# Router logits from the unnormalised residual, choice of experts ahead of the norm's scalings

**Profile.** One profiled execution on the slowest core, in us unless ns is written; L12 is line 12 of the kernel. 1 busy time (PEld: TensorE's weight loads), 2 busy tenths in 40 slices (PEclk: granted clock), 3 DMA queues, 4 the chain that ended last, 5 costly groups with the idle time before them and its releaser, 6 DMA issues. The chain is left out here.

```text
span 2164.8 us, 26493 instructions
## 1 busy us (share of the span) xinstructions
PE 2008.4 (93%) x10460; PEld 1148.1 (53%) x10460; DVE 763.7 (35%) x1673; ACT 405.7 (19%) x864; POOL 96.9 (4%) x92
## 2 busy tenths in 40 slices
PE   5999998897999999999799799999998999898999
PEld 2767885633334334333465433333333766577887
DVE  3367549334111111112456211111111698711411
ACT  2013322221011011011225211111111232421101
POOL 0000006000000000001000100000000000000000
PEclk8999999997999999999899899999999999798999
DMA  9731349123999999999632599999999623233240
GB/s 359 257 134 40 117 173 397 62 85 139 407 423 400 403 425 409 407 415 397 252 117 87 187 428 427 429 408 429 428 428 417 242 107 119 78 132 122 78 156 20
DMA packets 114669, 570.29 MB, mean 263 GB/s; under 512 B 6289, under 2 KB 20881, under 8 KB 89985
## 3 DMA queue, kind: packets, MB, share of 16 engines
q1 hardware_dynamic: 105440, 537.71, 62.2%
q0 software_dynamic: 6688, 25.65, 3.2%
q10 hardware_dynamic: 2432, 5.38, 0.6%
HBM read 560.20 MB, written 8.52 MB: 263 GB/s over the span
## 5 line engine op out<-in xcount | busy, mean ns | idle before, releaser
L604 PE MATMUL banks<-pages,weight_ring 128*128 128x256 f32 (+1 forms) x1664 | 377.6, 388 | 5.1 <-ACT pages L1732 1.6
L604 PEld LDWEIGHTS banks<-pages,weight_ring 128*128 128x128 f32 x1664 | 317.7, 192 | 65.8 <-issue 18.6
L2064 DVE TENSOR_TENSOR pages<-banks,pages 128x512 f32<-128x512 f32 (+3 forms) x231 | 137.9, 631 | 380.5 <-PE banks L992 178.0
L1085 PE MATMUL banks<-weight_ring,pages 128*64 128x512 f32 x964 | 217.5, 597 | 4.7 <-DMA weight_ring<-in_moe_w_gate 2.0
L1022 PE MATMUL banks<-weight_ring,pages 128*64 128x512 f32 x896 | 201.6, 602 | 8.5 <-issue 4.3
L1835 ACT ACTIVATE pages<-banks 128x512 f32<-128x512 f32 (+1 forms) x147 | 82.5, 572 | 670.5 <-PE banks L1022 127.4
L2064 DVE TENSOR_TENSOR pages<-pages 128x256 f32<-128x256 f32 (+10 forms) x270 | 171.3, 655 | 11.1 <-PE banks L840 3.8
L2064 DVE TENSOR_TENSOR pages<-pages,banks 128x512 f32<-128x512 f32 (+1 forms) x41 | 28.2, 688 | 400.6 <-PE banks L1085 175.6
L1085 PEld LDWEIGHTS banks<-weight_ring,pages 128*64 128x64 f32 x964 | 67.4, 137 | 147.8 <-issue 133.4
L1022 PEld LDWEIGHTS banks<-weight_ring,pages 128*64 128x64 f32 x896 | 63.9, 139 | 138.6 <-issue 132.0
L1707 ACT ACTIVATE pages<-banks 128x256 f32<-128x256 f32 (+2 forms) x172 | 67.9, 419 | 340.3 <-PE banks L604 220.7
(11 more groups left out here) (334 smaller groups left out, 2201.6 us busy)
## 6 DMA issues: line engine op xcount, KB each, us to landing
weight_ring<-in_moe_w_down SPq DMA_DIRECT2D x64, 2048.0 KB, 18.1
weight_ring<-in_moe_w_gate SPq DMA_DIRECT2D x62, 2048.0 KB, 17.2
weight_ring<-in_moe_w_up SPq DMA_DIRECT2D x62, 2048.0 KB, 18.7
weight_ring<-in_ada_w SPq DMA_DIRECT2D x24, 2048.0 KB, 19.5
weight_ring<-in_even_w_in SPq DMA_DIRECT2D x18, 2048.0 KB, 19.5
weight_ring<-in_odd_w_in SPq DMA_DIRECT2D x8, 2048.0 KB, 8.3
weight_ring<-in_odd_w_out SPq DMA_DIRECT2D x6, 2048.0 KB, 8.7
weight_ring<-in_odd_w_qkv SPq DMA_DIRECT2D x3, 2048.0 KB, 14.1
```

What stands on the lines that cost most here:

```text
L604: last = pe.matmul(b[:, 0:w], s[:, k, m * P:(m + 1) * P], src(k)[:, t0:t0 + w], start=(k == 0), stop=(k == nk - 1))
L1085: last = pe.matmul(to, xg[:, par, k, 64 * half:64 * half + 64], rows, start=(half == 0 and k == 0), stop=(half == 1 and k == 3))
L2064: return dve.tensor_tensor(out_, a, b, op)
```

**Starting point.**

| | before |
|---|---|
| time, median of 3 runs (lowest to highest) | 2168.53 us (2164.88 to 2169.53) |
| the profiled execution: its time, its span | 2166.65 us, 2164.8 us |
| busy share of the span: TensorE, VectorE, ScalarE, GpSimd | 93%, 35%, 19%, 4% |
| layer 0: norm sum ends, sigmoid ends, choice complete, rank products end | 476.1, 489.3, 495.2, 501.4 us |
| layer 0: token rows evacuated to HT, last of their stores lands | 493.2, about 498 us |
| layer 0: slots' token ids known, gathered rows land, transposed rows evacuated, number of passes known | 505.1, 510.2, 512.9, 513.6 us |
| layer 1: norm sum ends, sigmoid ends, choice complete, rank products end | 1206.7, 1216.5, 1221.8, 1224.1 us |
| layer 1: token rows evacuated to HT, slots selected, number of passes known, first expert product | 1218.5, 1226.0, 1226.7, 1232.8 us |

**Reference program.**

```python
h2 = rms_norm(x, norm_ffn_g[layer]) * (1.0 + sc2) + sh2          # sc2, sh2: one row per token set

def routed_moe(h2d, router_w, router_b, w_gate, w_up, w_down):
    aff = jax.nn.sigmoid(jnp.dot(h2d, router_w).astype(F32))
    sel = (aff + router_b.astype(F32)).reshape(n_tok, N_GROUPS, EXPERTS_PER_GROUP)
    group_score = jnp.sum(lax.top_k(sel, TOP_K)[0], axis=-1)
    grp = jnp.argmax(group_score, axis=-1)
    in_group = jnp.take_along_axis(sel, grp[:, None, None], axis=1)[:, 0]
    _, local = lax.top_k(in_group, TOP_K)
    expert = grp[:, None] * EXPERTS_PER_GROUP + local
    wts = jnp.take_along_axis(aff, expert, axis=1)
    wts = wts / jnp.sum(wts, axis=-1, keepdims=True)
    # ... each token goes through its two experts, the results are added by these weights
```

**Change tried.** The router's logits are now linear in the raw residual. With r the root's reciprocal of a token, g the norm's gain and c = shift x router weights, the logits are r (X . (g x router_w)) + c.

- `router_gains`: VectorE multiplies g into the router's columns, ahead of the last residual updates. TensorE takes the products of X with them between the norm's sum and the wait for the root.
- `router_c`: TensorE works out c (16 values for each token set) far ahead: for layer 0 in the seventh level of the first mixer's scan, for layer 1 in the norm and the projections of its mixer.
- Behind the root, TensorE turns the roots to token columns and folds the four partial products; only then comes the spread. VectorE multiplies the roots in and adds c, and ScalarE takes the sigmoid.
- The choice comes ahead of the scalings on VectorE. The scalings run by token set, first set 0, then set 1, and the turns to token rows and their evacuations come behind them, in the same order. On ScalarE the shifts come behind the sigmoid, and all evacuations of token rows behind all the shifts.
- The rank products and the counts become nt + 1 products of 16 (nt + 1) columns each, on a zero-padded copy of the choice (before: 14 products of 16 columns in layer 0, 5 in layer 1).
- The first slots are selected as soon as the ranks are known and the turn of the last set's first half has been made; the copy for the seventeenth column follows behind. The number of passes is worked out ahead of three of the four sorted tables, and the token ids are taken within the sort.
- The two small tables that the choice of layer 1 needs are loaded ahead of nine blocks of expert weights.

Also changed, and not shown below: the banks that the stage starts with, the places of three clears, and the order of one copy and one store in the ScalarE part of layer 0's experts of 96 rows.

```diff
+    def norm_order(n, w):
+
+        sets = range(w // NX)
+        return [(k, s) for s in sets for k in range(KT)] if n else [(k, s) for k in range(KT) for s in sets]
...
+        def router_shift(l):
+
+            job = ("rc", l)
+            b = open_job(job)
+            at = VEC["router_w"][0]
+            for k in range(KT):
+                last = pe.matmul(b[0:32, 0:2], small[:, at + 16 * k:at + 16 * k + 32], mod[:, l, 24 + k, 0:2],
+                                 start=(k == 0), stop=(k == KT - 1))
+            close_job(job, last)
+
+        def router_shift_rows(l):
+
+            wait_taken(pe, ("rc", l))
+            job = ("rcb", l)
+            b = open_job(job)
+            for s in range(2):
+                last = pe.matmul(b[:, 16 * s:16 * s + 16], S("tiny", 17 + s, 1)[0:32].broadcast_to([32, P]),
+                                 ident[0:32, 0:16], start=True, stop=True)
+            close_job(job, last)
+
+        def columns_sum(stage, squares, kt, w, weights=None, between=None, rooted=None):
...
+            if between:
+                between()
             pe.wait_ge(sem("norm_root"), 2 * NORMS.index(stage) + 2)
+            if rooted:
+                rooted()
...
+            if step == 9:
+                router_shift(0)
             if step == 11:
                 ada_fold(2, 12)
+        router_shift_rows(0)
...
-            columns_sum(f"norm_e{l}", pages(4, 4096).rearrange("p (k t) -> p k t", k=KT), KT, w)
-            job = ("router_part", l)
-            b = open_job(job)
-            at = VEC["router_w"][0]
-            for k in range(KT):
-                j = k % 4
-                pe.wait_ge(sem("norm_h"), norm_before(f"norm_e{l}") + (k + 1) * (nt // 2))
-                last = pe.matmul(b[32 * j:32 * j + 32, 0:w], small[:, at + 16 * k:at + 16 * k + 32], H[:, k, 0:w],
-                                 start=(k < 4), stop=(k >= 4), tile_position=(0, 32 * j))
-            close_job(job, last)
-
-            for t in range(nt):
-                for half in range(2):
-                    job = ("h_tok", l, t, half)
+
+            def router_products():
+
+                for s in range(nt // 2):
+                    job = ("router_part", l, s)
                     b = open_job(job)
-                    for k in range(4):
-                        last = pe.transpose(b[:, k * P:(k + 1) * P], H[:, 4 * half + k, t * P:(t + 1) * P], ident)
+                    for k in range(KT):
+                        j = k % 4
+                        wait_taken(pe, SOURCE[f"norm_e{l}"](k))
+                        last = pe.matmul(b[32 * j:32 * j + 32, 0:NX],
+                                         router_gains[:, 128 * s + 16 * k:128 * s + 16 * k + 32],
+                                         X[:, k, s * NX:(s + 1) * NX],
+                                         start=(k < 4), stop=(k >= 4), tile_position=(0, 32 * j))
                     close_job(job, last)
-                if t == 0:
-                    wait_taken(pe, ("router_part", l))
-                    job = ("router", l)
-                    b = open_job(job)
-                    for t2 in range(nt):
-                        last = pe.matmul(b[:, 16 * t2:16 * t2 + 16], router_part[:, t2 * P:(t2 + 1) * P],
-                                         S("fold", 0, 16), start=True, stop=True)
-                    close_job(job, last)
-
+
+            def token_roots():
+
+                job = ("tok", l)
+                b = open_job(job)
+                if nt == 4:
+                    last = pe.matmul(b[:, 0:4], RS, ident.rearrange("p (j c) -> p j c", c=32)[:, :, 0],
+                                     start=True, stop=True)
+                else:
+                    for a in range(2):
+                        last = pe.matmul(b[64 * a:64 * a + 64, 0:2], RS[:, 0:64],
+                                         ident.rearrange("p (t a c) -> p t a c", a=2, c=32)[:, :, a, 0],
+                                         start=True, stop=True)
+                close_job(job, last)
+                job = ("router", l)
+                b = open_job(job)
+                for t in range(nt):
+                    wait_taken(pe, ("router_part", l, t // 2))
+                    last = pe.matmul(b[:, 16 * t:16 * t + 16], router_part[:, t * P:(t + 1) * P],
+                                     S("fold", 0, 16), start=True, stop=True)
+                close_job(job, last)
+
+            columns_sum(f"norm_e{l}", pages(4, 4096).rearrange("p (k t) -> p k t", k=KT), KT, w,
+                        between=router_products, rooted=token_roots)
             pe.wait_ge(sem("chosen"), l + 1)
             job = ("rank", l)
             b = open_job(job)
-            for t in range(nt):
-                for t2 in range(t + 1):
-                    pe.matmul(b[:, 16 * t:16 * t + 16], before if t2 == t else ones, chosen[:, t2],
-                              start=(t2 == 0), stop=(t2 == t))
-            for t in range(nt):
-                last = pe.matmul(b[:, 64:80], ones, chosen[:, t], start=(t == 0), stop=(t == nt - 1))
+            for back in range(nt + 1):
+                last = pe.matmul(b[:, 0:16 * (nt + 1)], ones if back else before,
+                                 choices[:, 64 - 16 * back:64 - 16 * back + 16 * (nt + 1)],
+                                 start=(back == 0), stop=(back == nt))
             close_job(job, last)
+
+            for t, half in token_halves(nt):
+                job = ("h_tok", l, t, half)
+                b = open_job(job)
+                pe.wait_ge(sem("norm_h"), norm_before(f"norm_e{l}") + 8 * (t // 2) + 4 * half + 4)
+                for k in range(4):
+                    last = pe.transpose(b[:, k * P:(k + 1) * P], H[:, 4 * half + k, t * P:(t + 1) * P], ident)
+                close_job(job, last)
             start = (MOE0, MOE1)[l]
...
+                    between=lambda: router_shift(1))
...
         filled_by_now(("norm_e1", "sum"))
+        put(before, tab("before"), "slots_loaded")
+        put(pages(11, 512, 128), tab("slots"), "slots_loaded")
         put(pages(5, 1024, 512), rows_ahead(1, 2)[:, 0], "ahead_landed")
         for k in (1, 3):
             for a in range(2):
                 put(AHEAD[2][k][a], rows_ahead(0, k, 1, "moe_w_up")[:, 0, 512 * a:512 * a + 512], "ahead_landed")
-        put(before, tab("before"), "slots_loaded")
-        put(pages(11, 512, 128), tab("slots"), "slots_loaded")
         pool.memset(pages(6, 2048), 0.0).then_inc(sem("acc_cleared"), 1)
...
             root(f"norm_e{l}", w)
+            for s in range(nt // 2):
+                evac(("router_part", l, s), router_part[:, s * NX:(s + 1) * NX], NX)
+            act.wait_ge(sem("logits"), l + 1)
+            act.activation(rt[:, 0:16 * nt], bank(("router", l))[:, 0:16 * nt], ACT.Sigmoid)\
+                .then_inc(taken_sem(("router", l)), 1)
             shift(f"norm_e{l}", l, 1, w)
-            evac(("router_part", l), router_part[:, 0:w], w)
-            b = result(act, ("router", l))
-            act.activation(rt[:, 0:16 * nt], b[:, 0:16 * nt], ACT.Sigmoid).then_inc(taken_sem(("router", l)), 1)
-
-            for t in range(nt):
-                for half in range(2):
-                    evac(("h_tok", l, t, half), HT[:, t, half * 512:(half + 1) * 512])
+
+            for t, half in token_halves(nt):
+                evac(("h_tok", l, t, half), HT[:, t, half * 512:(half + 1) * 512])
...
-            return result(dve, (stage, "spread"))
 
         def scaled(stage, l, n, w):
 
-            r = rstd(stage, w)
-            for k in range(KT):
-                for s in range(w // NX):
-                    sl = slice(s * NX, (s + 1) * NX)
-                    last = dve.scalar_tensor_tensor(H[:, k, sl], X[:, k, sl], gain[:, l, n, k, s:s + 1], r[:, sl],
-                                                    ALU.mult, ALU.mult)
-                    last.then_inc(sem("norm_scaled"), 1)
+            r = result(dve, (stage, "spread"))
+            for k, s in norm_order(n, w):
+                sl = slice(s * NX, (s + 1) * NX)
+                last = dve.scalar_tensor_tensor(H[:, k, sl], X[:, k, sl], gain[:, l, n, k, s:s + 1], r[:, sl],
+                                                ALU.mult, ALU.mult)
+                last.then_inc(sem("norm_scaled"), 1)
...
+        def router_scaled(l, sets):
+
+            w_ = vec("router_w").rearrange("p (k e) -> p k e", e=16)
+            for s in range(sets):
+                tt(router_gains[:, 128 * s:128 * s + 128].rearrange("p (k e) -> p k e", e=16), w_,
+                   gain[:, l, 1, :, s].unsqueeze(2).broadcast_to([P, KT, 16]), ALU.mult)
...
-            link(dve.memset(weight_of, 0.0))
             link(tt(weight_of[:, 0:nt, 0:16], by_tok(m16, 16), wide(win, 16), ALU.mult))
 
         def experts(l, nt):
             w = nt * P
-            scaled(f"norm_e{l}", l, 1, w)
+            stage = f"norm_e{l}"
+            rstd(stage, w)
+            dve.memset(rank, -1.0)
```

(109 more changed lines are left out.)

4 lines of the change are left out of this document (removed).

**Predicted.** Two serial stretches ahead of the expert loops, with TensorE waiting and the DMA nearly idle, were taken to delay the DMA-bound loop. -4.3 - 3.7 + 1 = -7 us gave 2161.5 us, range 2157 to 2166.

**Effect.** New time over old: 0.9939, so faster.

| | before | after |
|---|---|---|
| first comparison, median (lowest to highest) | 2169.0 us (2164.88 to 2169.53) | 2153.8 us (2152.53 to 2156.42) |
| the profiled execution: its time, its span | 2166.65, 2164.8 us | 2153.47, 2151.6 us |

The ratio after to before is 0.9939, with a 95% interval of 0.9923 to 0.9955: 13.2 us less, between 9.8 and 16.7. The forecast had the direction right and was about half of it: 7 us.

A forecast was written before the change was run, and what follows sets the result against it.

The forecast's parts named there:

- Layer 0's stage: Stretch ahead of layer 0's experts: the expert loop was to start near 511 us, 4.3 us gained.
- products of X behind the norm's sum: Layer 0's router: partial products fit behind the sum that ends at 476.1 us and take 2 us.
- an early sigmoid: Layer 0: sigmoid to end near 480.6 us instead of 489.3, with 8.7 us won at the choice.
- the way to the gather: Layer 0: gather waits for stores instead of token ids, leaving at about 504 us instead of 506.0; about 2 us remain.
- the number of passes: Layer 0, behind the gather: it held TensorE until 515.4 us and would be known long before, so the loop starts near 511.
- Layer 1's stage: Ahead of layer 1's experts: the product that picks rows starts near 1222.7 us instead of 1226.4, 3.7 us gained.
- Order of choice and scalings: Layer 0: choice ends near 486.5 us, then 6.4 us of scalings; HT is full at 498.7 instead of 493.2.
- the added products: First mixer: 8 small products for the shift, where TensorE is busy, cost about 1 us.
- The strongest way to the other side: Gather past 508 us, scan stalled 3 us, layer 1's gain lost in ahead loads: about 2171 us; slower given 0.05.

The follow-up runs named there:

- the second: Comparison that ran the changed kernel again, unchanged, against the kernel before: median 2152.1 us against 2168.58 us, ratio 0.9924 (0.9908 to 0.9940).

**Why the prediction was right in direction and too small.**

The forecast was 7 us less, 2161.5 us, in a range of 2157 to 2166. Measured were 2153.8 us, 13.2 us less by the ratio (0.9939). The main cause of the measured outcome is the rework of the two stages ahead of the experts, which became 5.0 and 2.4 us shorter, 8.0 having been forecast. The rest, and nearly all that the forecast missed, comes from the products added for the router's shift, which were to cost time and gained some: added alone to the kernel before, with nothing that used them, they made it 6.7 us faster (ratio 0.9969, 0.9957 to 0.9981), by two side effects outside the stages that the traces put at 2.7 and 2.2 us.

- **Layer 0's stage: 4.3 us forecast, 5.0 measured.** From the end of the last residual update to the first expert product it took 39.8 to 41.4 us in five traces of kernels with the old stage (four of them at 41.3 to 41.4) and 36.0 in both traces of the changed one. The steps were as forecast: products of X behind the norm's sum in 1.9 us (forecast 2), an early sigmoid (5.0 us behind that update instead of 15.2, a gain of 10.3; forecast 8.7), and most of the gain lost on the way to the gather. VectorE now makes 6.4 us of scalings behind the choice, ScalarE's 3.9 us of evacuations come behind the shifts, and the gather waits for the last store. It left 3.1 us earlier (forecast 2). The other 2.2 us lie behind the gather (7.2 us to the first expert product instead of 9.4), where TensorE no longer waits for the number of passes, as forecast.
- **Layer 1's stage: 3.7 us forecast, 2.4 measured.** The forecast had the product that picks rows start as soon as the token rows are evacuated, 16.8 us behind the last update. The evacuations ended after 17.4 us and the product started another 1.5 us later, a step that was left out, so 1.7 us were won there. The other 0.7 us came behind it and were not forecast: before, the small products there ran at half clock (until 1235.3 us), after at full clock from 1216.5 us on.
- **Order of choice and scalings.** The forecast priced the choice ahead of the scalings as a part of the gain and did not ask what the stage would be with the raw-residual products alone. The changed kernel with its scalings ahead of the choice again had shorter stages still, 32.3 and 22.7 us instead of 36.0 and 24.5, and a median of 2148.25 us instead of 2152.1 in the same comparison (the intervals of their ratios to the kernel before overlap). So the new order, in which TensorE's turns to token rows also come behind the rank products, is no part of the gain; it costs 3.7 and 1.8 us, since in layer 0 the token rows and their stores then become what the gather waits for. What the raw-residual products give alone wasn't measured: in that kernel, 9.0 us shorter than before in layer 0, 3.6 us lay ahead of the complete choice, 3.3 between it and the gather, where the merged rank products took 2.4 us instead of 6.2, and 2.2 behind the gather.
- **The step that failed: the added products were priced at 1 us of cost, and they gain about 5 by the traces, 6.7 by the time of the kernel before with them alone (4.1 to 9.3).** Their own work is small (the last four records of it take 0.58 us at 379 us). They are jobs in a rotation of banks (the parts of PSUM in which TensorE's results wait to be taken), and they lengthen the code.
  - *Banks.* The next projection asks for bank 4 by number. In the kernel before, the scan's next-to-last step held that bank, so TensorE stood idle for 3.5 us and then ran the first 8 products at half clock (5.4 us instead of 3.7). With the rotation shifted by one job it waits 0.8 us for an earlier release. That is 2.7 us; with the bank alone changed in the kernel before, 2.1 us were won there, and the kernel took 0.9985 of the time (0.9973 to 0.9998). This could have been read ahead: the idle 3.5 us stand in the trace of before, and the rotation in the code.
  - *Code position.* In the first round behind the jump back of layer 0's expert loop, TensorE had a gap of 2.1 us (2.3 and 2.8 in two other traces) behind the tenth product of a block, with nothing that it waited for; the instruction queue moved 8 packets between 600 and 740 us. Ten tiny products added near 19 us, with nothing else changed, removed the gap and left 3 packets. What that is worth in time isn't shown: that kernel took 0.9991 of the time (0.9979 to 1.0004), and the loop as a whole differed by 1.8 us in the mean between the traces with the gap and those without. The Trainium skill, "Runtime: NRT & Kernel Launch", section "Instruction fetch mechanics", says that instructions are refilled in blocks of 16 KiB and that a taken branch to a block that isn't held forces a fetch before execution goes on. The traces agree so far as they show it: a gap behind the jump with 8 packets on the instruction queue, and no gap with 2 or 3 packets once more code lies ahead of the loop. Which block is missing no run here shows.
- **The strongest way to the other side** assumed that the added products would stall the scan by 3 us and that the late token rows would hold the gather to past 508. Neither came; the second did bind the gather, only earlier.

The steps add up to 5.0 + 2.4 + 2.7 + 2.2 = 12.3 us (11.9 with the loop's 1.8 for the last), inside the 9.8 to 16.7 of the first comparison and just below the 13.0 to 20.0 of the second. The medians of the two lie 15.2 and 16.5 us below before. What of that is more than these steps isn't settled: up to the last residual update ahead of layer 0's experts, two traces of the same code differed by 3.6 us, as TensorE's half-clock stretches fell elsewhere.

**What to carry to other kernels.**

Added work is priced by more than its own time: where jobs take their PSUM banks in turn and one place asks for a bank by number, one more job ahead of it changes which result that place waits for, so walk the rotation to that place and see whose release it will need. When a chain is shortened, redo the question of what ends last for every consumer behind it: here the choice came 10 us earlier and the gather 3, because the data it gathers had been moved behind the choice. And before a difference of some 5 us is explained from one pair of traces, take a second trace of each, and look for the steps that all traces of one kind share.

**What the runs showed of the hardware.**

Ten added products of two columns, near 19 us, took a gap of 2.1 us out of a loop at 680 us, so here the amount of code ahead of a hardware loop decided whether TensorE stood still in it; a gain in the kernel's time beyond noise was not shown for it (0.9991, 0.9979 to 1.0004). The idle 3.5 us of TensorE at 381 us were followed by 3.4 us at a granted clock of one half in three traces with that wait (from 385.3, 384.1 and 386.9 us), and the 8 products behind it took 5.37 us; with the wait cut to 1.6 us they took 3.67. And the half-clock stretches in the first 60 us fell differently in two executions of the same kernel: 30.4 to 44.0 and 47.4 to 50.8 us in one trace of before, 29.1 to 32.5 and 42.8 to 49.6 in the other, which was 2.3 us ahead at 40 us and 1.9 us from 130 us on.
